# A decoder trunk's MLP with all weight tiles as plain fp32, loaded in pairs into a ring of twelve

**Profile.** The page is one execution under the profiler, slowest core; times in us unless marked ns, Lnnn a source line. Parts: engine busy times, 40 slices in busy tenths (PEclk is TensorE's granted clock), DMA queues, the critical chain, the costliest instruction groups (busy, mean ns, idle before and its releaser), DMA issues.

```text
span 661.4 us, 7797 instructions; the slowest of 8 cores (644.4 to 661.4 us)
## 1 busy us (share of the span) xinstructions
PE 526.3 (80%) x3000; PEld 451.4 (68%) x3000; DVE 409.5 (62%) x593; ACT 238.3 (36%) x337; POOL 242.6 (37%) x145
## 2 busy tenths in 40 slices
PE   0139986998998999999996995999769657865864
PEld 0039986987998989898986994985446434643554
DVE  0698585556467243535011372237799999999996
ACT  1654426666345633132213211124243224223421
POOL 2135211113200261111107725472075468456751
PEclk9998996999999999999999796599698789777967
DMA  5801100222458541001406535656056546754620
GB/s 133 224 32 33 64 11 22 63 64 65 113 167 263 160 128 33 33 1 67 93 1 208 161 97 160 192 206 254 21 187 211 169 161 203 213 185 150 203 96 32
DMA packets 59294, 80.67 MB, mean 122 GB/s; under 512 B 15964, under 2 KB 43760, under 8 KB 59256
## 3 DMA queue, kind: packets, MB, share of 16 engines
q1 hardware_dynamic: 50904, 72.54, 35.4%
q0 software_dynamic: 1536, 4.21, 2.0%
q10 hardware_dynamic: 6816, 3.41, 1.7%
HBM read 71.19 MB, written 8.96 MB: 121 GB/s over the span
## 4 chain that ended last, share of the span: by engine, by line
DVE 41%; PE 37%; issue 7%; ACT 6%; DMA 6%; another core or an unknown queue 2%; SPq 0%; DVEq 0%; ACTq 0%
DVE acc_u L1371 14%; DVE acc_d L1371 7%; PE PS L1609 6%; PE PS L1610 6%; PE PS L1614 6%; DVE acc L1096 4%; DMA x_all<-xT 3%; DVE x_all L1030 2%; DMA bv_d<-nat 2%; DVE acc_o L1316 2%; DVE acc_u L1369 1%; PE PS L1508 1%; PE PS L1668 1%; PE PS L1692 1%
## 5 line engine op out<-in xcount | busy, mean ns | idle before, releaser
L405 POOL TENSOR_TENSOR lo_c<-raw_c,hi_c 128x1024 fp32r<-128x1024 f32 x41 | 110.3, 2712 | 93.0 <-ACT hi_c L950 93.0
L1609 PE MATMUL PS<-act_hi,hi_a 128*128 128x342 f32 x384 | 127.1, 335 | 0.9 <-ACT hi_a L731 0.9
L1610 PE MATMUL PS<-act_lo,hi_a 128*128 128x342 f32 x384 | 123.1, 325 | 0.0
L416 POOL TENSOR_TENSOR lo_a<-raw_a,hi_a 128x1024 fp32r<-128x1024 f32 x16 | 41.5, 2594 | 213.8 <-ACT hi_a L731 213.8
L1371 DVE SCALAR_TENSOR_TENSOR acc_u<-raw_c,a2s,acc_u 128x512 f32<-128x512 f32 x56 | 96.1, 1717 | 2.8
L1609 PEld LDWEIGHTS PS<-act_hi,hi_a 128*128 128x128 f32 x384 | 74.2, 193 | 2.1 <-issue 2.0
L1610 PEld LDWEIGHTS PS<-act_lo,hi_a 128*128 128x128 f32 x384 | 74.4, 194 | 1.0 <-issue 1.0
L950 ACT ACTIVATE hi_c<-raw_c 128x1024 fp32r<-128x1024 f32 x41 | 42.3, 1053 | 79.3 <-DMA raw_c<-wup 52.3
L1614 PE MATMUL PS<-act_hi,lo_a 128*128 128x342 f32 x384 | 68.5, 321 | 0.0
L1815 PE MATMUL PS<-hi_c,uT_lo 128*128 128x512 f32 x64 | 27.3, 517 | 48.5 <-DVE uT_lo L1436 48.5
L1614 PEld LDWEIGHTS PS<-act_hi,lo_a 128*128 128x128 f32 x384 | 62.3, 190 | 0.0
(11 more groups left out here) (334 smaller groups left out, 1034.7 us busy)
## 6 DMA issues: line engine op xcount, KB each, us to landing
raw_c<-wup SPq DMA_DIRECT2D x32, 512.0 KB, 4.2
raw_c<-wdn SPq DMA_DIRECT2D x32, 512.0 KB, 4.4
raw_a<-win SPq DMA_DIRECT2D x23, 512.0 KB, 4.8
x_all<-xT SPq DMA_DIRECT2D x3, 1368.0 KB, 21.4
wo_t<-wo SPq DMA_DIRECT2D x8, 512.0 KB, 10.4
spare_a<-win SPq DMA_DIRECT2D x6, 512.0 KB, 7.4
kn_d<-nat SPq DMA_DIRECT2D x4, 512.0 KB
kn_g<-kn_d SPq DMA_DIRECT2D x8, 256.0 KB, 5.0
```

Of the source, the lines that this page charges most:

```text
L405: eng.tensor_tensor(lo_c[i][:, :], raw_c[:, j % N_RAW, :], hi_c[i][:, :].bitcast(F32), ALU.subtract).then_inc(m_lo[mode], 1)
L416: eng.tensor_tensor(lo, raw, hi.bitcast(F32), ALU.subtract).then_inc(w_lo_done, 1)
L1609: pe.matmul(out, hi[:, k, 0:m], act_hi[:, k, cs], start=(k == 0), stop=False)
L1610: pe.matmul(out, hi[:, k, 0:m], act_lo[:, k, cs], start=False, stop=False)
```

**Starting point.**

| | us |
|---|---|
| median of 3 runs | 655.14 (655.06 to 659.48) |
| profiled execution, span of the slowest core (2) | 661.4 |
| spans of the other cores | 644.4 to 655.0 |
| TensorE busy (matmul), share of the span | 526.3 (80%) |
| VectorE busy | 409.5 (62%) |
| ScalarE busy | 238.3 (36%) |
| GpSimd busy | 242.6 (37%) |

**Computes.**

```
h = x + mix @ w_o                        # w_o 1024 x 1024
u = relu(rmsnorm(h, ln2) @ w_up)         # w_up 1024 x 4096
y = rmsnorm(h + (u * u) @ w_down, ln_f)  # w_down 4096 x 1024
```

**Patch.** All 64 tiles are treated as F. The down product, too, takes the plain activations, `uT_f`, which ScalarE copies from PSUM. `high`, `mlp_low`, `a2_hi`, `a2_lo`, `uT_hi`, `uT_lo`, `hi_c` and `lo_c` go. The space becomes a ring of 12 pairs of tiles, `raw_c[q]`, and one load brings a pair (1 MB). A pair's load waits until VectorE and TensorE have used both tiles of the pair 12 before. The first twelve loads wait for whatever held their place, each at its own point of SP's order. A down tile's sample product is one instruction of 1024 columns. `STEPS` counts the sample products up to a tile (two for up, one for down).

```diff
-MODE_UP0, MODE_UP, MODE_DN = "FFPP", "FFPF", "PPPP"
-N_RAW, N_PART = 8, 8
+N_RAW = 12
+STEPS = [sum(1 + (t[0] == "up") for t in STREAM[:_j + 1]) for _j in range(len(STREAM))]
...
+        raw_at = [ACT_AT + 8192 * i for i in range(6)] + [RING_A + 8192] + [ACT_AT + 8192 * i for i in (6, 7)] + [RING_B + 8192 * i for i in range(3)]
+        raw_c = [place(f"raw_c{i}", [P, 2, D], a) for i, a in enumerate(raw_at)]
...
+        def weight_c(j):
+            return raw_c[j // 2 % N_RAW][:, j % 2]
         def mlp_loaded(eng, j):
-            eng.wait_ge(mlp_in[j % N_RAW], 16 * (j // N_RAW + 1))
+            q = j // 2
+            eng.wait_ge(mlp_in[q % N_RAW], 16 * (q // N_RAW + 1))
...
-            def load_mlp(j):
-                kind, c, i = STREAM[j]
-                o = j - N_RAW
+            def load_mlp(q):
+                kind, c, i = STREAM[2 * q]
+                o = q - N_RAW
                 if o >= 0:
-                    sp.wait_ge(samp_step, 2 * o + 2)
-                    if MODES[o] == "F":
-                        sp.wait_ge(mlp_done, o + 1)
-                    else:
-                        sp.wait_ge(m_lo[MODES[o]], parts_by(MODES[o], o))
-                src = wup[c, i] if kind == "up" else wdn[PER * c + i]
-                sp.dma_start(raw_c[:, j % N_RAW, :], src).then_inc(mlp_in[j % N_RAW], 16)
+                    sp.wait_ge(samp_step, STEPS[2 * o + 1])
+                    sp.wait_ge(mlp_done, 2 * o + 2)
+                src = wup[c, i:i + 2] if kind == "up" else wdn[PER * c + i:PER * c + i + 2]
+                sp.dma_start(raw_c[q % N_RAW][:, :, :], src.rearrange("i p d -> p i d")).then_inc(mlp_in[q % N_RAW], 16)
...
             sp.wait_ge(u_made, NT)
-            for j in range(6):
-                load_mlp(j)
+            for q in range(3):
+                load_mlp(q)
+            sp.wait_ge(s_made, NT)
+            for q in range(3, 6):
+                load_mlp(q)
             sp.wait_ge(s_ready, NT)
             sp.dma_start(ssm_o, ST[:, :, :]).then_inc(out_done, 16)
-            sp.wait_ge(s_made, NT)
-            for j in range(6, len(STREAM)):
-                load_mlp(j)
+            sp.wait_ge(aux_taken, len(AUX_AT))
+            load_mlp(6)
+            sp.wait_ge(o_made, 1)
+            sp.wait_ge(out_done, 6 * 16)
+            load_mlp(7)
+            sp.wait_ge(mix_ready, 1)
+            load_mlp(8)
+            sp.wait_ge(wo_done, 2)
+            sp.wait_ge(wo_sums, 2 * KT)
+            for q in range(9, len(STREAM) // 2):
+                load_mlp(q)
...
-            for j in PARTS:
-                if j == PARTS[2]:
-                    pool.wait_ge(mix_ready, 1)
-                    pool.wait_ge(out_done, 6 * 16)
-                if MODES[j] == "P":
-                    mlp_low(pool, j)
...
-            act.activation(a2_hi[:, :], a2_f[:, :], ACT.Copy).then_inc(a2_hi_ready, 1)
...
-                if j + AHEAD in PARTS:
-                    high(j + AHEAD)
...
-                    act.activation(uT_hi[:, HALF * (side % 2):HALF * (side % 2 + 1)], PS[:, 5 + side % 2, :], ACT.Copy).then_inc(uT_hi_ready, 1)
+                    act.activation(uT_f[:, HALF * (side % 2):HALF * (side % 2 + 1)], PS[:, 5 + side % 2, :], ACT.Copy).then_inc(uT_ready, 1)
...
-                    for f in range(2):
-                        sample(acc_d[:, f, :], w[:, f * HALF:(f + 1) * HALF], us[:, PER * c + i:PER * c + i + 1], (c, i) == (0, 0), 1)
+                    sample(acc_d.rearrange("p f n -> p (f n)"), w[:, :], us[:, PER * c + i:PER * c + i + 1], (c, i) == (0, 0), 0)
...
-                    dve.tensor_tensor(uT_lo[:, ss], PS[:, 5 + side % 2, :], uT_hi[:, ss].bitcast(F32), ALU.subtract).then_inc(uT_lo_ready, 1)
...
-                if MODES[j] == "F":
-                    mlp_loaded(pe, j)
-                    last = run(raw, a2_f, True, True)
-                else:
-                    ...
+                mlp_loaded(pe, j)
+                x = a2_f if up else uT_f
+                for f in range(2):
+                    k = 2 * i + f if up else PER * (c % 2) + i
+                    out = PS[:, c % 2 if up else 2 + f, :]
+                    start = (i == f == 0) if up else (c == i == 0)
+                    stop = (i == PER - 1 and f == 1) if up else (c == NCH - 1 and i == PER - 1)
+                    last = pe.matmul(out, x[:, k * P:(k + 1) * P], w[:, f * HALF:(f + 1) * HALF], start=start, stop=stop, skip_group_check=True)
                 last.then_inc(mlp_done, 1)
```

More of the change, by code:

```diff
@@ L139, in splits @@
     return sum(not own(i) for i in range(n + 1))
-def parts_by(mode, j):
-    return MODES[:j + 1].count(mode)
 def hymba_share(nc, xT, xN_d, lnr, prm_d, real, win, wo, wup, wdn, tab_d, cache_k, cache_v, cache_lf, conv_in, ssm_in,
@@ L282, in hymba_share @@
         xN, ln2_b, lnf_b = (place(t, [P, D], RING_A + 16384 + 4096 * i) for i, t in enumerate(("xN", "ln2_b", "lnf_b")))
[L285 to L290, removed]
+        raw_at = [ACT_AT + 8192 * i for i in range(6)] + [RING_A + 8192] + [ACT_AT + 8192 * i for i in (6, 7)] + [RING_B + 8192 * i for i in range(3)]
+        assert len(raw_at) == N_RAW and ACT_AT + 65536 <= RING_A
+        raw_c = [place(f"raw_c{i}", [P, 2, D], a) for i, a in enumerate(raw_at)]
         CK_AT = RING_A + 28672
         a2_f, u_f, h_n, junk = (place(t, [P, D], CK_AT + 4096 * i) for i, t in enumerate(("a2_f", "u_f", "h_n", "junk")))
-        a2_hi, a2_lo, uT_hi, uT_lo = (place(t, [P, D], X_AT + 4096 * i, F32R) for i, t in enumerate(("a2_hi", "a2_lo", "uT_hi", "uT_lo")))
+        uT_f = place("uT_f", [P, D], X_AT)
         u_n, acc_d = (place(t, [P, 2, HALF], X_AT + 16384 + 4096 * i) for i, t in enumerate(("u_n", "acc_d")))
@@ L341, in hymba_share @@
             "wo_done", "wo_sums", "h_ready", "sq2_ready", "sums2_ready", "ss2_made", "std2_ready", "a2_ready"))
-        a2_turned, a2_f_ready, a2_hi_ready, a2_lo_ready = (sem(s) for s in ("a2_turned", "a2_f_ready", "a2_hi_ready", "a2_lo_ready"))
+        a2_turned, a2_f_ready = sem("a2_turned"), sem("a2_f_ready")
         mlp_in = [sem(f"mlp_in{i}") for i in range(N_RAW)]
-        m_hi, m_lo = sem("m_hi"), {"P": sem("m_lo_pool"), "V": sem("m_lo_dve")}
         samp_step, u_sums, us_ready, dn_sums = sem("samp_step"), sem("u_sums"), sem("us_ready"), sem("dn_sums")
-        mlp_done, relu_done, u_ready, u_turned, uT_hi_ready, uT_lo_ready = (sem(s) for s in (
-            "mlp_done", "relu_done", "u_ready", "u_turned", "uT_hi_ready", "uT_lo_ready"))
+        mlp_done, relu_done, u_ready, u_turned, uT_ready = (sem(s) for s in ("mlp_done", "relu_done", "u_ready", "u_turned", "uT_ready"))
         rs2_ready = sem("rs2_ready")
@@ L386, in weight @@
             return raw_a[:, r % 3], hi, lo, raw_in[r % 3], 16 * (r // 3 + 1)
[L388 to L396, removed]
-        def mlp_loaded(eng, j):
-            eng.wait_ge(mlp_in[j % N_RAW], 16 * (j // N_RAW + 1))
[L401 to L405, removed]
+        def weight_c(j):
+            return raw_c[j // 2 % N_RAW][:, j % 2]
+        def mlp_loaded(eng, j):
+            q = j // 2
+            eng.wait_ge(mlp_in[q % N_RAW], 16 * (q // N_RAW + 1))
         def wait_used(eng, n):
@@ L945, in _ @@
             act.activation(OQ[:, :, :], OQ[:, :, :], ACT.Exp, scale=-0.5).then_inc(ors_ready, 1)
[L947 to L950, removed]
             def squared(i, f):
@@ L1416, in _ @@
                 mlp_loaded(dve, j)
-                if j + 1 < len(STREAM) and MODES[j + 1] == "V":
-                    mlp_low(dve, j + 1)
-                w = raw_c[:, j % N_RAW, :]
+                w = weight_c(j)
                 if kind == "up":
@@ L1425, in _ @@
                 else:
-                    for f in range(2):
-                        sample(acc_d[:, f, :], w[:, f * HALF:(f + 1) * HALF], us[:, PER * c + i:PER * c + i + 1], (c, i) == (0, 0), 1)
+                    sample(acc_d.rearrange("p f n -> p (f n)"), w[:, :], us[:, PER * c + i:PER * c + i + 1], (c, i) == (0, 0), 0)
                 if j == 0:
-                    dve.wait_ge(a2_hi_ready, 1)
-                    dve.tensor_tensor(a2_lo[:, :], a2_f[:, :], a2_hi[:, :].bitcast(F32), ALU.subtract).then_inc(a2_lo_ready, 1)
                     token_factor(0)
[L1432 to L1435, removed]
-                    dve.tensor_tensor(uT_lo[:, ss], PS[:, 5 + side % 2, :], uT_hi[:, ss].bitcast(F32), ALU.subtract).then_inc(uT_lo_ready, 1)
             dve.wait_ge(mlp_done, len(STREAM))
@@ L1784, in side @@
             def side(c):
-                pe.wait_ge(samp_step, 2 * POS["up", c, PER - 1] + 2)
+                pe.wait_ge(samp_step, STEPS[POS["up", c, PER - 1]])
                 if c == 0:
@@ L1794, in side @@
                 if c >= 2:
-                    pe.wait_ge(uT_lo_ready, c - 1)
+                    pe.wait_ge(uT_ready, c - 1)
                 for i in range(PER):
@@ L1801, in _ @@
             for j, (kind, c, i) in enumerate(STREAM):
-                up, raw = kind == "up", raw_c[:, j % N_RAW, :]
```

(12 more changed lines are left out.)

9 lines of the change are left out of this document (removed).

**Estimate beforehand.** VectorE, slowed by GpSimd's subtractions, was taken to bound the MLP. Savings of 6.4 us at the start, 58.1 in the stream and 1.8 at the end make 66.3, from 655.14 to 589 us; range 583 to 608.

**Effect.** The kernel now needs 9.8% less time.

The four executions of the changed kernel have a median of 603.58 us (590.96 to 618.0) against 655.1 before; two of the four, 613.12 and 618.0, had two cores of one die at a lower clock than the rest and are left out of the comparison. The ratio of the others to the kernel before is **0.9024, 95% interval 0.896 to 0.9089**: 591 us on the 655.1 of before, 10% faster. The profiled execution took 594.03 us; its slowest core (4) has a span of 592.3 us, 1.7 less than its total.

What follows compares the result with a forecast made beforehand.

Steps and rivals of the forecast that it cites:

- VectorE was the bound because of GpSimd: MLP: VectorE sets the time; a product costs up to 3.5 times as much beside a GpSimd subtraction.
- VectorE's sum of 95 us: MLP: VectorE's remaining work after the change, 95 us against 178 us that the stage has before.
- TensorE's stream of 119.9 us: MLP: all 64 tiles plain plus side pieces take TensorE 119.9 us, making it the new bound.
- (b): MLP: TensorE's clock does not stay full; at 0.82 the stream is 146 us, the time 615; chance 0.07.
- (d): MLP: slower than before, TensorE's whole stream at 1.2 GHz, 240 us, the time 709; chance 0.03.
- (c): MLP: VectorE stays slow because something other than GpSimd slows it; time near 643 us; chance 0.05.
- Start and end: Around the MLP: first matmul 6.4 us earlier, at 468.1; 6.9 us from `h_n` to the end, saving 1.8.
- The loads: MLP weights: 33.6 MB need 253 GB/s to land in time; 300 GB/s taken, so no wait.
- Rival (a): MLP: DMA becomes the bound, the last pair landing 14 us late; time 603 us; chance 0.15.
- these waits cost nothing: SP's queue before pairs 7 to 9: new waits cost 0, as nine queued pairs keep DMA busy past 480.
- the sign: MLP: evidence expected in the trace, no wait of TensorE for VectorE or DMA above 1 us.
- The carry to the median: Whole kernel: the difference worked out on core 2, 66.3 us, is taken from the median of 655.14.

Runs made afterwards that it cites:

- store_own_sem: Changed kernel with the state's store signalling its own semaphore, which only SP awaits, ahead of pair 7; ratio 0.8996 to the kernel before.
- ring_of_8: Changed kernel with the loads of before, 512 KB each into a ring of 8 single tiles; ratio 0.9026 to the kernel before.

**Why the prediction was right, and where it wasn't.**

Forecast 589, measured 591 on the 655.1 of before (profiled 594.03), in the range. The mechanism is the one that I gave. That the two lie only 2 us apart is partly luck: the interval of the ratio is 587 to 595 us.

- **VectorE was the bound because of GpSimd.** Shown from both sides: taken away in the kernel before, 32 us of stream gone; put back into the changed kernel, nearly all of the gain gone.
- **VectorE's sum of 95 us.** Measured 89.8 busy. The 1024-wide product took 1.284, within my 1.23 to 1.35.
- **TensorE's stream of 119.9 us**, 120.1 to `h_n`. Measured 120.5 on every core where nothing waits. Over 465 to 535 us the granted clock is 1.00 on seven cores and 0.98 on core 0, so rivals (b) and (d) fell in the executions compared; (c) fell with 751 ns.
- **Start and end.** First MLP matmul 9.6 us after the `w_o` records begin, as forecast; tail 6.9 as forecast.
- **The loads.** I took 300 GB/s. While the ring filled, core 4 moved 304 to 350 GB/s in windows of 10 us, and the last load was in some 35 us before the stream's end. Rival (a) fell.
- **The step that failed** is the one on SP's new waits, "these waits cost nothing". I followed who stood behind them on SP, which was covered, and not who else waits for the same semaphore. The store moved behind 6 MB of loads, and `out_done` let VectorE go only at 469.00 us on core 4, 18.5 after the store's issue; VectorE's first product waited 4.8 us for it (2.3 to 5.9 by core). Pair 7 waited as well and went out at 469, not by 459, though DMA had enough to do. TensorE then found the sums for its first side piece not ready: 0 to 3.5 us of the stream, by core. On core 4 the stream is 121.5, 1.0 over the undisturbed 120.5, with a wait of 0.6 us. On cores 0, 2 and 7 TensorE waited 1.4 to 1.7 us, which is over the 1 us that I had set as the sign. Core 0, with the longest stream (124.0), lost more than its wait of 1.5 us: behind it the granted clock fell to 0.74 over 465 to 470 us, and the eight matmul records that follow took 5.29 us, where others take 3.60. Cores 2 and 7 waited as long and kept 1.00; why core 0 didn't is open.
- **The carry to the median.** Taking a difference on one core and the median of the times was sound here, but the arrival of the cores spreads by 17 us, which is more than any term of the sum but one. The stream's own shift, 55 to 59 us by core, with 5.0 to 6.5 from the lead-in and some 1.8 from the tail, gives 62 to 67; the forecast had 66.3.

**What to carry to other kernels.**

Ask of each elementwise pass on GpSimd what VectorE does at the same time: an instruction that reads SBUF there can cost VectorE more than doing the work itself (1.22 us against about 2). Price a removed pass by what it blocked, not by its own busy time. When a store or load moves in a queue, list every wait on its semaphore on every engine, not only what is queued behind it.

**What the runs showed of the hardware.**

- A 128x512 fp32 product with two SBUF inputs on VectorE takes 751 ns alone, 752 beside GpSimd fills, 1591 on average beside GpSimd subtractions of 2.6 us. One with a single large input (`TENSOR_SCALAR`) takes 486 ns alone, 838 on average beside the fills and 1739 beside the subtractions.
- A 256 KB store issued behind 6 MB of loads in one queue landed 16.8 and 18.8 us after its issue (store_own_sem, cores 4 and 7), behind 3 MB 9.7 us (ring_of_8, core 4); from ScalarE's queue, with DMA as busy, VectorE did not wait for it.
- Over 465 to 535 us of the changed kernel all eight cores at once moved 315 to 339 GB/s each; the kernel before moved 153 to 165 over its MLP.
